# Another order of three weight loads, and a later load of the per-layer inputs, in a two-layer recurrent decoder step on eight cores

## The chip, the cores and the metric

One Trainium2 chip, all 8 cores. Each core runs the same program on its own share of the batch: one prompt of 2048 tokens and 16 samples of one token. The cores exchange nothing. The metric is the device time in microseconds of the slowest core; lower is better.

## What is computed

Layer 0 has two branches that share one input projection: the Griffin branch A (an RG-LRU) and the Mamba-2 branch B (an SSD scan). Their results are concatenated and go through one output projection. Layer 1 is an HGRN2 layer. The reference, cut to layer 0:

```python
def layer_ab(h, p, ...):
    u = rmsnorm(h, norm_w) @ w_in
    a_x, a_gate, b_z, b_xbc, b_dt = jnp.split(u, [...], axis=-1)
    a_xc, new_ac = causal_conv(a_x, s_ac, a_conv_w, a_conv_b)
    a_y, new_ah = rg_lru(a_xc, s_ah, ...)
    a_out = a_y * jax.nn.silu(a_gate)
    xbc, new_bc = causal_conv(b_xbc, s_bc, b_conv_w, b_conv_b)
    xbc = jax.nn.silu(xbc)
    bx, bb, bcm = jnp.split(xbc, [D_B, D_B + G_B * N_B], axis=-1)
    ...
    y, new_bs = ssd_scan(bx4, dt, a_neg, bb, bcm, s_bs)
    y = (y + b_d[:, None] * bx4) * jax.nn.silu(b_z)
    ...                                  # RMSNorm over groups gives b_out
    mix = jnp.concatenate([a_out, b_out], axis=-1) @ w_out
    h = h + mix
    h = per_layer_embed(h, p, ple_w, ple_g)   # h + sigmoid(h @ w_gate) * (p @ w_proj)
```

## The kernel before

The prompt is worked off in two passes (`ps` 0 and 1) of 1024 tokens. A pass goes through branch A (projections, convolutions, gates, recurrence), branch B (the SSD scan in 8 chunks of 128 tokens and 2 groups, and the output projection), a seam with the per-layer embedding, layer 1 by heads, and a second seam. Activations stay in on-chip memory the whole time. Inside a pass nothing is scheduled at run time: the tables `ORDER[...]` list for each engine and stage the steps in the order of issue, and semaphores tie the engines together. `enter(engine, ("a", ps))` makes an engine wait until all engines have ended branch A of that pass.

**Weights.** They stream from HBM into a ring `wb` of 8 parts, cast from f32 to bf16. Every load is one DMA that GpSimd issues at L2597. A block of 1024 x 512 takes 2 parts. `FIXED` gives the place of each block of layer 0: parts 4 and 5 hold the B-C weights `b_bc` and after them the first output block `("ab_out", 0)`; parts 6 and 7 hold `a_x` 0, `a_x` 1 and then the first gate block `("b_z", 0)`; parts 0 and 1 hold `b_x` 0, `b_x` 1 and then the second gate block `("b_z", 1)`; parts 2 and 3 hold `a_g` 0, `a_g` 1 and then the second output block `("ab_out", 1)`. `weight_order()` gives the order of issue. Before a load GpSimd waits for `w_free` of the block that it overwrites, which TensorE gives with its last product on it; for `b_bc` that is the step `bxb.7` of branch A. GpSimd issues in order, so a load also waits for all loads ahead of it.

In pass 0 GpSimd has nothing but these loads in branch A. In pass 1 it also works off 16 of the 32 sample units of the SSD state (`su.16` to `su.31`, `sample_unit`, L2605 to L2616, with VectorE's sum of each at L2097); its table `('a', 1, 'pool')` puts the loads between the units as `ld.k`, and `A_USED[k]` names the block that must be used up for that step.

**TensorE around the change.** Branch A ends with the last convolutions (L987). Branch B begins in pass 0 with `z.0 xt.0 zb.0 seg.0 xt.1 dec.0 seg.1 yo.0 op.0 opb.0 op.1 ...`: `z` (L1138) and `zb` (L1144) are the SiLU gate's two halves, on `b_z` 0 and 1; `yo` is L1170; `op` and `opb` (both L1050) are the two halves of one output block of 128 features, 16 matmuls together, and `op.0` to `op.3` read `("ab_out", 0)`, `op.4` to `op.7` read `("ab_out", 1)`. In pass 1 it begins `xt.0 z.0 zb.0 dec.0 yo.0 seg.0 xt.1 op.0 opb.0`. The sums of `op` are added into the residual by VectorE (L2201). VectorE also builds the diagonal `dI` (L2267) at the start of branch B.

**SyncE.** After branch A it loads the norm weights `wbn` (L2781) and at once the per-layer inputs `pin_b` (`load_p`, L2689, 1 MB); then it waits for the end of branch B. TensorE transposes `pin_b` in the steps `pt.0` and `pt.1` at L1244, late in branch B.

Of the kernel before, what the change touches and what calls it, by code (L numbers as in the profile page):

```python
# [179 lines left out]
def weight_order():  # L180

    out = []
    for ps in range(2):
        out += [("a_x", 0, ps), ("b_x", 0, ps), ("a_g", 0, ps), ("b_bc", 0, ps), ("a_x", 1, ps), ("a_g", 1, ps), ("b_x", 1, ps)]
        out += [("b_z", 0, ps), ("b_z", 1, ps), ("ab_out", 0, ps), ("ab_out", 1, ps), ("ab_out", 2, ps), ("ab_out", 3, ps)]
        out += [("ple_g", 0, ps), ("ple_p", 0, ps), ("ple_g", 1, ps)]
        for p in range(8):
            if p == 5:
                out += [("c_out", 0, ps), ("c_out", 1, ps)]
            out += [("c_v", p, ps), ("c_g", p, ps), ("c_f", p, ps), ("c_q", p, ps)]  # L190
        out += [("c_out", 2, ps), ("c_out", 3, ps)]
        out += [("ple_g", 2, ps), ("ple_p", 1, ps), ("ple_g", 3, ps)]
    return out
# [35 lines left out]
def weight_ring(order, size):  # L229

    at, held, out = 0, [-1] * RING, []
    for i, key in enumerate(order):
# [13 lines left out]

A_USED = (("a_x", 0), ("a_g", 0), ("a_x", 1), ("b_x", 1))

ORDER = {
# [252 lines left out]
def write_program(counts):  # L504
# [5 lines left out]
    with ExitStack() as es:  # L510
        pe, act, dve = Engine(nc.tensor), Engine(nc.scalar), Engine(nc.vector)
        pool, sp = Engine(nc.gpsimd), Engine(nc.sync)
        sems = {}

        def signal(engine, name, step=1):
            s = Signal(nc, es, counts, engine, name, step)
            sems[name] = s.sem
            signals.append(s)
            return s
# [209 lines left out]
        def weight_here(key):  # L729
            return w_in[PLACES[WPOS[key]][0]].at(key)  # L730
# [7 lines left out]
        def end_of(name, phase):  # L738
# [28 lines left out]
        a_dv, a_x, a_sq, a_nrm = (signal(act, n) for n in ("a_dv", "a_x", "a_sq", "a_nrm"))  # L767
# [5 lines left out]
        a_v, a_f, a_q, a_g, a_ln, a_sce, a_e1, a_em, a_kt, a_osq, a_hn, a_rs = (  # L773
            signal(act, n) for n in ("a_v", "a_f", "a_q", "a_g", "a_ln", "a_sce", "a_e1", "a_em", "a_kt", "a_osq", "a_hn", "a_rs"))
# [1801 lines left out]
        def pool_program():  # L2576
# [11 lines left out]
            def load_weights(used):  # L2588

                nonlocal done  # L2590
                while done < len(WEIGHTS) and all(j <= used for j in PLACES[done][1]):
                    key = WEIGHTS[done]
                    W, row0, kc, col0, n = weight_source(D, key[0], key[1])
                    for j in PLACES[done][1]:
                        pool.wait_ge(*marks.at("w_free", WEIGHTS[j]))
                    src = W[row0:row0 + 128 * kc, :].rearrange("(k p) f -> p k f", p=128)[:, :, col0:col0 + n]
                    G.dma_start(out=weight(key), in_=src).then_inc(*w_in[PLACES[done][0]].up(key))  # L2597
                    done += 1
# [35 lines left out]
            for st, k in a_order(1, "pool"):  # L2634
                if st == "su":
                    sample_unit(k)
                else:
                    load_weights(WPOS[(*A_USED[k], 1)])
            load_weights(WPOS[("ple_g", 1, 1)])
# [16 lines left out]
        def sync_program():  # L2656
# [25 lines left out]
            def load_x(ps):  # L2682
                for g in range(2):
                    r0 = ps * TH + g * 512
                    Q.dma_start(out=xin[g][:], in_=D["xp"][r0:r0 + 512, :].rearrange("(j p) f -> p j f", p=128)).then_inc(*x_in[g].up(ps))

            def load_p(ps, layer):
                r0 = ps * TH
                Q.dma_start(out=pin[layer][:], in_=D["pp"][layer, r0:r0 + TH, :].rearrange("(j p) f -> p j f", p=128)).then_inc(*p_in.up(ps, layer))  # L2689
# [31 lines left out]
            def ssd_late():  # L2721
                for u in range(2):
                    sp.wait_ge(*p_out.at("c_out", 0, 1, 3, u))
                sp.wait_ge(*y_out[2].at(0, 5))
                ssd_units(LATE_S, 32)

            def layer_c(ps):
                if ps == 0:
                    ssd_first()
                    sp.wait_ge(*d_kt.at(ps, 14))  # L2730
                    load_p(ps, 1)
                if ps == 1:
                    for h in range(16):
                        for u in range(2):
                            if h > 0:
                                sp.wait_ge(*hS_out[u].at(h - 1))
                                sp.wait_ge(*a_hs.at("c", h - 1, u))
                            Q.dma_start(out=hs_S[:, 8 * u:8 * u + 8, :], in_=D["sc"][8 * u:8 * u + 8, h, :, :].rearrange("b k v -> k b v")).then_inc(*hS_in[u].up(h))
                        if h == 14:
                            sp.wait_ge(*d_kt.at(ps, 14))  # L2740
                            sp.wait_ge(*p_hs.at("k", 14))
                            load_p(ps, 1)
                        for u in range(2):
                            sp.wait_ge(*d_hs.at("S", h, u))
                            Q.dma_start(out=O["cs"][8 * u:8 * u + 8, h, :, :].rearrange("b k v -> k b v"), in_=hs_S[:, 8 * u:8 * u + 8, :]).then_inc(*hS_out[u].up(h))

            def store(ps):
                for j in range(NCH):
                    r0 = ps * TH + j * 128
                    sp.wait_ge(*d_y.at(ps, j))  # L2750
                    Q.dma_start(out=O["y_p"][r0:r0 + 128, :], in_=yo[j % 3][:]).then_inc(*y_out[j % 3].up(ps, j))
# [25 lines left out]
            for ps in range(2):  # L2777
                if ps == 1:
                    ssd_late()
                enter(sp, ("a", ps))  # L2780
                Q.dma_start(out=wbn[:], in_=D["b_norm_w"].rearrange("(o h) -> o h", o=1).partition_broadcast(128)).then_inc(*wn_in.up(ps))  # L2781
                load_p(ps, 0)
                enter(sp, ("b", ps))
                if ps == 1:
                    Q.dma_start(out=psn[:], in_=D["psm"][0]).then_inc(*ps_in.up(0))
                layer_c(ps)
                enter(sp, ("c", ps))
                Q.dma_start(out=wnf[:], in_=D["norm_f"].rearrange("(o h) -> o h", o=1).partition_broadcast(128)).then_inc(*wf_in.up(ps))
                if ps == 0:
                    load_x(1)  # L2790
                else:
                    Q.dma_start(out=psn[:], in_=D["psm"][1]).then_inc(*ps_in.up(1))
                    rows()
                store(ps)
                ended("sp", ("s", ps, 1))
            last()

        def enter(engine, phase):

            for name in ("pe", "act", "dve", "sp", "pool"):  # L2800
                engine.wait_ge(*end_of(name, phase))
# [3 lines left out]
        vector_program()  # L2805
        pool_program()
        sync_program()
    return nc

# [72 lines left out]
```

## Time and profile before

| | |
|---|---|
| median of 3 runs | 1747.49 us (1741.35 to 1822.93) |
| profiled execution | 1739.5 us |
| its span, slowest core (core 0) | 1738.4 us |
| spans of the 8 cores | 1707.3 to 1738.4 us |
| TensorE busy, core 0 | 1523.3 us, 88% |
| VectorE busy | 1234.8 us, 71% |
| ScalarE busy | 1154.3 us, 66% |
| GpSimd busy | 317.1 us, 18% |
| chain that ended last | TensorE 54%, DMA 13%, ScalarE 11%, VectorE 11%, issue 9% |

In the trace PE is TensorE's matmuls, PEld its weight loads, DVE VectorE, ACT ScalarE, POOL GpSimd, SPq SyncE's DMA issues. Starts are in us from the span's start. A row may merge several like instructions (x16); its duration is from the first start to the last end. In square brackets stands the idle time before the row and what ended it. Pass 0's branch B begins near 198 us, pass 1's near 1008 us.

### The profile page before, as it was taken

The numbers are of one execution on the slowest core, as the hardware profiler recorded it, in microseconds if no ns is written. First come the engines' busy times: TensorE is split into PE (matmuls) and PEld (weight loads), VectorE is DVE, ScalarE is ACT, GpSimd is POOL, SyncE is SP. The second block draws the span as 40 slices with busy tenths as digits, with TensorE's granted clock in tenths as the row PEclk, the third lists the DMA queues.
The fourth block names the chain that finished last, engine by engine and source line by source line (L and its number), as shares of the span: only waits on it lengthen the run. The fifth ranks groups of instructions, "written<-read, shape, count | busy, mean of one in ns | idle before, by whom it ended". The sixth has DMA issues, their size and how long they took to land.

```text
span 1738.4 us, 32148 instructions; the slowest of 8 cores (1707.3 to 1738.4 us)
## 1 busy us (share of the span) xinstructions
PE 1523.3 (88%) x10791; PEld 853.2 (49%) x10970; DVE 1234.8 (71%) x1916; ACT 1154.3 (66%) x1799; POOL 317.1 (18%) x265
## 2 busy tenths in 40 slices
PE   5999798899989999789689989989888889988598
PEld 4444354544655555445334445544555455545355
DVE  4666569847888767846677878946777786868556
ACT  4788739837878667736467848846777775668424
POOL 1000000023343314200365410011212011111000
PEclk8999999989999999899899999989999999989699
DMA  9223721166585455665446371065766577654633
GB/s 195 37 32 43 116 43 26 26 109 79 69 123 101 66 64 92 127 158 108 106 96 124 71 139 26 2 100 71 123 121 121 122 145 134 97 126 100 131 65 114
DMA packets 230869, 162.97 MB, mean 94 GB/s; under 512 B 8547, under 2 KB 222863, under 8 KB 230646
## 3 DMA queue, kind: packets, MB, share of 16 engines
q0 software_dynamic: 114448, 80.26, 35.0%
q1 hardware_dynamic: 116262, 80.66, 16.8%
q8 instruction: 92, 1.51, 0.4%
q14 instruction: 67, 0.55, 0.1%
HBM read 205.65 MB, written 35.82 MB: 139 GB/s over the span
## 4 chain that ended last, share of the span: by engine, by line
PE 54%; DMA 13%; ACT 11%; DVE 11%; issue 9%; POOL 2%; DVEq 0%; ACTq 0%; SPq 0%; POOLq 0%; another core or an unknown queue 0%
PE pb L868 19%; PE pb L1050 6%; PE pb L1260 5%; PE pb L1200 4%; PE pb L1389 4%; DMA hs_S<-sc 3%; DMA cs<-hs_S 3%; DMA wb<-ab_w_in 3%; DMA wb<-ab_w_out 2%; PE pb L987 2%; PE pb L858 2%; PE pb L1018 1%; ACT L63 1%; DMA y_p<-yo 1%; DVE c_U L2505 1%
## 5 line engine op out<-in xcount | busy, mean ns | idle before, releaser
L868 PE MATMUL pb<-xnT,wb 128*128 128x512 bf16 x2349 | 555.8, 388 | 34.7 <-DVE hs_S L2492 8.0
L868 PEld LDWEIGHTS pb<-xnT,wb 128*128 128x128 bf16 x2432 | 236.0, 99 | 309.4 <-issue 58.8
L63 ACT ACT_TABLE_LOAD x179 | 229.7, 1283 | 3.1
L1050 PE MATMUL pb<-mixT,wb 128*128 128x512 bf16 x497 | 116.0, 385 | 10.4 <-DMA wb<-ab_w_out 7.4
L1389 PE MATMUL pb<-wb,xnT 128*128 128x256 bf16 x1024 | 119.6, 273 | 4.9 <-ACT rstd L1569 1.5
L1260 PE MATMUL pb<-xnT,wb 128*128 128x512 bf16 x499 | 119.3, 379 | 0.8
L1200 PE MATMUL pb<-mixT,wb 128*128 128x512 bf16 x459 | 108.4, 391 | 8.3 <-DVE mixT L2543 4.0
L1389 PEld LDWEIGHTS pb<-wb,xnT 128*128 128x128 bf16 x1024 | 99.7, 98 | 24.0 <-issue 7.2
L2597 POOL DMA_DIRECT2D wb<-c_w_in x64 | 57.0, 896 | 262.1 <-PE pb L858 108.8
L1826 ACT ACTIVATE plesg<-pb 128x512 f32<-128x512 f32 x64 | 37.9, 595 | 91.3 <-PE pb L1260 82.4
L2505 DVE SCALAR_TENSOR_TENSOR c_U<-c_U,c_sce,pb 128x128 f32<-128x128 f32 x224 | 77.7, 347 | 24.4 <-DVE c_U L2505 1.4
L2645 POOL TENSOR_TENSOR hs_S<-hs_S,hs_eg 128x1024 f32<-128x1024 f32 x16 | 37.9, 2370 | 274.8 <-ACT hs_eg L1916 189.2
L2443 DVE TENSOR_TENSOR_SCAN c_B<-onesF,c_g 128x1024 f32<-128x1024 f32 x32 | 73.1, 2285 | 20.7 <-ACT c_g L1893 20.7
L1050 PEld LDWEIGHTS pb<-mixT,wb 128*128 128x128 bf16 x512 | 50.0, 99 | 68.4 <-issue 13.6
L2218 DVE TENSOR_TENSOR hT<-hT,pb 128x1024 f32<-128x1024 f32 x32 | 38.9, 1218 | 56.0 <-PE pb L1200 55.8
L1200 PEld LDWEIGHTS pb<-mixT,wb 128*128 128x128 bf16 x470 | 46.5, 100 | 63.8 <-issue 16.0
L1260 PEld LDWEIGHTS pb<-xnT,wb 128*128 128x128 bf16 x512 | 49.5, 98 | 56.5 <-issue 0.3
L2201 DVE TENSOR_TENSOR hT<-hT,pb 128x1024 f32<-128x1024 f32 x32 | 39.0, 1218 | 40.5 <-PE pb L1050 40.5
L2492 DVE TENSOR_TENSOR hs_S<-hs_S,pb 128x1024 f32<-128x1024 f32 x32 | 38.6, 1218 | 39.2 <-ACT hs_S L1947 21.1
L2347 DVE TENSOR_TENSOR plesg<-plesg,pb 128x512 f32<-128x512 f32 x64 | 43.7, 683 | 29.4 <-ACT plesg L1826 23.4
L1795 ACT CAST xnT<-hT 128x1024 bf16<-128x1024 f32 x32 | 33.2, 1043 | 43.6 <-DVE hT L2218 43.5
L2597 POOL DMA_DIRECT2D wb<-ple_gate x8 | 7.2, 904 | 300.6 <-PE pb L1144 158.5
(339 smaller groups left out, 3280.1 us busy)
## 6 DMA issues: line engine op xcount, KB each, us to landing
wb<-c_w_in POOLq DMA_DIRECT2D x64, 512.0 KB, 10.5
wb<-ab_w_in POOLq DMA_DIRECT2D x18, 1024.0 KB, 12.5
hs_S<-sc SPq DMA_DIRECT2D x32, 512.0 KB, 5.6
cs<-hs_S SPq DMA_DIRECT2D x32, 512.0 KB, 4.9
xin<-xp SPq DMA_DIRECT2D x4, 2048.0 KB, 13.2
wb<-ab_w_out POOLq DMA_DIRECT2D x8, 1024.0 KB, 13.2
wb<-ple_gate POOLq DMA_DIRECT2D x8, 1024.0 KB, 8.7
wb<-c_w_out POOLq DMA_DIRECT2D x8, 1024.0 KB, 10.3
```

Source lines behind the costliest of these rows:

```text
L63: self.engine.preload_act_table_set(self.plan[n])
L868: i = T.matmul(pb[:, 512 * u:512 * u + 512], lhsT=wt[:, kc, fcol:fcol + 128], rhs=xnT[:, kc, 512 * u:512 * u + 512], start=kc == 0, stop=k ...
L1050: i = T.matmul(pb[:, t0:t0 + 512], lhsT=w[:, k, (c % 4) * 128:(c % 4) * 128 + 128], rhs=mixT[:, slots[k], t0:t0 + 512], start=k == 0, stop ...
L1200: i = T.matmul(pb[:, 512 * c:512 * c + 512], lhsT=w[:, k, f0:f0 + 128], rhs=mixT[:, slot(k), 512 * u:512 * u + 512], start=k == 0, stop=k ...
L1260: i = T.matmul(pb, lhsT=weight(key)[:, kc, (c % 4) * 128:(c % 4 + 1) * 128], rhs=xnT[:, kc, 512 * u:512 * u + 512], start=kc == 0, stop=kc ...
L1389: i = T.matmul(pb[:, j * 256:(j + 1) * 256], lhsT=xnT[:, kc, t0:t0 + 128], rhs=wv[:, kc, :], start=kc == 0, stop=kc == 7)
L2201: V.tensor_tensor(out=hT[:, c, 0:TH], in0=hT[:, c, 0:TH], in1=pb, op=ALU.add).then_inc(*d_out.up(name, ps, half, c))
L2218: V.tensor_tensor(out=h2, in0=h2, in1=pb.rearrange("p (c t) -> p c t", t=512), op=ALU.add).then_inc(*d_out.up(name, ps, 1, c2, u))
L2347: V.tensor_tensor(out=plesg[c % 2][:], in0=plesg[c % 2][:], in1=pb, op=ALU.mult).then_inc(*d_ple.up(ps, layer, u, c, 0))
L2443: V.tensor_tensor_scan(out=c_B[s][:], data0=onesF[:, 0:1].to_broadcast([128, TH]), data1=c_g[s][:, 0:TH], initial=0.0, op0=ALU.mult, op1=A ...
L2505: V.scalar_tensor_tensor(out=c_U[:, j, :], in0=c_U[:, j - 1, :] if j else Sc[:, h, :], scalar=c_sce[s][:, j:j + 1], in1=pb[:, j * 128:(j + ...
L2597: G.dma_start(out=weight(key), in_=src).then_inc(*w_in[PLACES[done][0]].up(key))
```

## The change

Three edits, and their counterpart in GpSimd's table for pass 1.

```diff
 def weight_order():
-        out += [("b_z", 0, ps), ("b_z", 1, ps), ("ab_out", 0, ps), ("ab_out", 1, ps), ("ab_out", 2, ps), ("ab_out", 3, ps)]
+        out += [("ab_out", 0, ps), ("b_z", 0, ps), ("b_z", 1, ps), ("ab_out", 1, ps), ("ab_out", 2, ps), ("ab_out", 3, ps)]
...
-A_USED = (("a_x", 0), ("a_g", 0), ("a_x", 1), ("b_x", 1))
+A_USED = (("a_x", 0), ("a_g", 0), ("b_bc", 0), ("a_x", 1), ("b_x", 1))
...
     ('a', 1, 'pool'): (
-        "su.16 su.17 su.18 su.19 su.20 ld.0 su.21 su.22 su.23 su.24 su.25 ld.1 su.26 su.27 su.28 ld.2 su.29 su.30 ld.3 su.31"),
+        "su.16 su.17 su.18 su.19 su.20 ld.0 su.21 su.22 su.23 su.24 su.25 ld.1 su.26 su.27 ld.2 su.28 ld.3 su.29 su.30 ld.4 su.31"),
...
                 Q.dma_start(out=wbn[:], in_=D["b_norm_w"].rearrange("(o h) -> o h", o=1).partition_broadcast(128)).then_inc(*wn_in.up(ps))
+                sp.wait_ge(*weight_here(("ab_out", 1, ps)))
                 load_p(ps, 0)
```

The first output block's load stands ahead of both gate blocks' loads in GpSimd's queue, in both passes. The ring places stay as they are. The load of the per-layer inputs waits on SyncE until the second output block has landed.

GpSimd's instructions in pass 0, of before (-) and of the change (+). `wb<-ab_w_in` are blocks of the input projection (`a_x`, `a_g`, `b_x`, `b_z`), `wb<-ab_w_out` the output blocks; the names in brackets are the signals waited for: `p_bx` comes from TensorE's products on the `b_x` and `b_bc` blocks, `p_ax` and `p_ag` from those on `a_x` and `a_g`.

```order
 L2597 DMA wb<-ab_w_in 128x8x512 [waits p_ag]
 L2597 DMA wb<-ab_w_in 128x8x512 [waits p_bx]
-L2597 DMA wb<-ab_w_in 128x8x512 [waits p_ax]
-L2597 DMA wb<-ab_w_in 128x8x512 [waits p_bx]
-L2597 DMA wb<-ab_w_out 128x8x512
+L2597 DMA wb<-ab_w_out 128x8x512 [waits p_bx]
+L2597 DMA wb<-ab_w_in 128x8x512 [waits p_ax]
+L2597 DMA wb<-ab_w_in 128x8x512 [waits p_bx]
 L2597 DMA wb<-ab_w_out 128x8x512 [waits p_ag]
 L2597 DMA wb<-ab_w_out 128x8x512 [waits p_out] x2
```

The output block went from the third place to the first, with a wait of its own for the B-C products.

GpSimd in pass 1, between the last operation of sample unit 27 (`late_S_196`) and the first of unit 28 (`late_S_195`):

```order
 L2612 TENSOR_TENSOR late_S_196<-late_S_196,late_W 128x512 [waits l_smp]
 L2616 TENSOR_TENSOR late_W<-late_S_196,s_Cb 128x512 [waits l_smp]
+L2597 DMA wb<-ab_w_out 128x8x512 [waits p_bx]
 L2605 TENSOR_TENSOR late_S_195<-late_S_195,s_dx 128x512 [waits sS_in0]
 L2609 TENSOR_TENSOR late_W<-late_Bb,s_dx 128x512 [waits bc_in,d_smp]
```

The output block's load stands there now, 13 instructions ahead of its old place, where the second gate block and the second output block are left. The load of the first gate block still stands between units 28 and 29.

SyncE in pass 1 (pass 0 likewise), from the last store of a sample state to the loads of layer 1; `w_in2` is the landing of a load into part 2 of the ring:

```order
 L2714 DMA bss<-late_S_196 128x4x128 [waits l_smp]
 L2781 DMA wbn<-b_norm_w 128x1024 [waits p_bcv,a_ag,d_smp]
-L2689 DMA pin_b<-pp 128x8x256
-L2785 DMA psn<-psm 16x256 [waits p_yt,a_yt,d_yn]
+L2689 DMA pin_b<-pp 128x8x256 [waits w_in2]
+L2786 DMA psn<-psm 16x256 [waits p_yt,a_yt,d_yn]
 L2738 DMA hs_S<-sc 128x8x128 x2
 L2745 DMA cs<-hs_S 128x8x128 x2
```

Nothing changed places; `pin_b` got a wait. On TensorE, VectorE and ScalarE every instruction keeps its place.

## Rows read from the trace of the kernel before

**Rows 1.** Cores' view: span and mean granted clock of cores 0, 5 and 7.
```profile
core 0: 1738.4 us, clock 0.954
...
core 5: 1736.1 us, clock 0.957
...
core 7: 1736.6 us, clock 0.956
```

**Rows 2.** Timeline of GpSimd, core 0, pass 0: start, duration, instruction, [idle before].
```profile
190.63 0.87 POOL L2597 DMA_DIRECT2D wb<-ab_w_in  x1 [15.06 <-PE pb L858]
191.49 0.88 POOL L2597 DMA_DIRECT2D wb<-ab_w_out  x1
194.28 0.87 POOL L2597 DMA_DIRECT2D wb<-ab_w_out  x1 [1.91 <-PE pb L858]
```

**Rows 3.** Timeline of TensorE, core 0, pass 0, 142 to 237 us.
```profile
142.29 0.35 PE L858 MATMUL pb<-xnT,wb 128*128 128x16 bf16 x8
...
203.94 2.65 PE L1144 MATMUL pb<-wb,xnT 128*128 128x512 bf16 x7 [3.03 <-DMA wb<-ab_w_in]
...
210.80 0.38 PE L1170 MATMUL pb<-Sb,xbcT 128*128 128x512 bf16 x1
216.09 2.29 PE L1050 MATMUL pb<-mixT,wb 128*128 128x512 bf16 x5 [4.91 <-DMA wb<-ab_w_out]
...
229.13 0.38 PE L1154 MATMUL pb<-xdt,btm 128*128 128x512 bf16 x1
...
236.46 3.40 PE L1050 MATMUL pb<-mixT,wb 128*128 128x512 bf16 x15
```

**Rows 4.** The same of core 5, 205 to 230 us.
```profile
205.31 1.89 PE L1144 MATMUL pb<-wb,xnT 128*128 128x512 bf16 x8 [2.47 <-DMA wb<-ab_w_in]
...
210.71 0.38 PE L1170 MATMUL pb<-Sb,xbcT 128*128 128x512 bf16 x1
216.24 13.22 PE L1050 MATMUL pb<-mixT,wb 128*128 128x512 bf16 x48 [5.15 <-DMA wb<-ab_w_out]
```

**Rows 5.** DMA issues near 125, 175, 190 and 194 us: KB, us to landing.
```profile
wb<-ab_w_in POOLq DMA_DIRECT2D x1, 1024.0 KB, 11.9
...
wb<-ab_w_in POOLq DMA_DIRECT2D x1, 1024.0 KB, 11.0
...
wb<-ab_w_in POOLq DMA_DIRECT2D x1, 1024.0 KB, 13.0
...
wb<-ab_w_out POOLq DMA_DIRECT2D x1, 1024.0 KB, 28.3
```

**Rows 6.** Timeline of TensorE, first output block in pass 0, cores 1 and 7.
```profile
211.05 10.52 PE L1050 MATMUL pb<-mixT,wb 128*128 128x512 bf16 x48 [3.52 <-DMA wb<-ab_w_out]
...
213.56 11.88 PE L1050 MATMUL pb<-mixT,wb 128*128 128x512 bf16 x48 [3.17 <-DMA wb<-ab_w_out]
```

**Rows 7.** Timeline of TensorE, pass 1: core 0 twice, then cores 5 and 7.
```profile
949.26 10.52 PE L868 MATMUL pb<-xnT,wb 128*128 128x512 bf16 x47
...
1017.41 3.40 PE L1050 MATMUL pb<-mixT,wb 128*128 128x512 bf16 x15 [2.52 <-DMA wb<-ab_w_out]
...
1014.88 3.61 PE L1050 MATMUL pb<-mixT,wb 128*128 128x512 bf16 x16 [0.26 <-DMA wb<-ab_w_out]
...
1014.27 3.61 PE L1050 MATMUL pb<-mixT,wb 128*128 128x512 bf16 x16 [1.60 <-DMA wb<-ab_w_out]
```

**Rows 8.** Timeline of VectorE, core 0, pass 0: its first addition of an output block.
```profile
222.49 1.22 DVE L2201 TENSOR_TENSOR hT<-hT,pb 128x1024 f32<-128x1024 f32 x1 [7.66 <-PE pb L1050]
```

**Rows 9.** Timeline of GpSimd, core 0, pass 1: the first operations of sample unit 28.
```profile
957.89 1.81 POOL L2605 TENSOR_TENSOR late_S<-late_S,s_dx 128x512 f32<-128x512 f32 x1 [7.32 <-DMA late_S<-sbs]
964.02 1.04 POOL L2609 TENSOR_TENSOR late_W<-late_Bb,s_dx 128x512 f32<-128x512 f32 x1 [4.32 <-DVE s_yT L2097]
```

**Rows 10.** The instructions on `pin_b`: count, duration in ns min/median/max, first and last start.
```profile
L1244 PE MATMUL pb<-identF,pin_b x32: 272/305/421, 331.4 to 1141.1; 128*128 128x128 f32 x32
```

**Rows 11.** Stretch 165 to 190 us: length, PE, PEld, DVE, ACT, POOL busy, clock, DMA, GB/s.
```profile
165.00:190.00 25.00, 24.52 (x148) 11.61 (x152) 15.50 (x48) 22.25 (x34) 0.87 (x1) 1.00 0.34 43
```

## The prediction

> **What bounds the kernel now.** I read the cores' view first, since the time is that of the slowest core. Core 0 sets the profiled span, 1738.4 us; cores 7 and 5 follow at 1736.6 and 1736.1 [rows 1], so a gain must come on all three. The profiled time of 1739.5 us lies 1.1 above that span. Then the page: TensorE is busy 88% of the span, and the chain that ended last is mostly its matmuls, so a stall of TensorE is on the path wherever VectorE has not run ahead of it. The stretch to look at is the seam between branch A and branch B, once per pass, because that is where the two weight loads in question are needed.
>
> GpSimd's timeline shows the loads as they go out in pass 0: the second gate block at 190.63 us, the first output block right behind it at 191.49, the second output block at 194.28 [rows 2]. TensorE's timeline shows who waits [rows 3]: `zb` (L1144) starts at 203.94 after 3.03 us without its gate weights, and `op` (L1050) at 216.09 after 4.91 us without the first output block. That block stood behind a load it has nothing to do with: its ring part was free when the last B-C product ended at about 142.5 us (row 142.29), 49 us before the load was issued. In pass 1 `op` waits 2.52 us for the same block [rows 7].
>
> **The output block's load, pass 0.** It moves ahead of both gate loads and will be issued at about 143 us. A 1 MB load lands 11.0 to 13.0 us after its issue where it is first in its queue [rows 5], so by about 156 us, some 50 us before `op` asks. The wait of 4.91 us goes to nothing. The issue itself (0.88 us of GpSimd, [rows 2]) costs nothing: GpSimd has only these loads in pass 0 and waits for TensorE between them.
>
> Behind the wait core 0 also ran slow. Its 48 matmuls from 216.09 last until 229.13, 13.04 us [rows 3]; core 1, which waited 3.52 us, ran the same 48 in 10.52 at the full 2.4 GHz [rows 6], so the last one's tail aside about 10.4 from start to next start. The difference, 2.7 us, is the half clock (1.2 GHz) after the idle time, and goes with it. Core 5: 5.15 us of wait and 13.22 against 10.52 [rows 4, 6], again 2.7. Core 7: 3.17 and 11.88, so 1.4 [rows 6]. Sum for `op`, pass 0: core 0 7.6, core 5 7.85, core 7 4.6 us.
>
> Is something else late next? `op` takes PSUM banks that ScalarE and VectorE empty; by the same order the second and third block need VectorE's first addition, and VectorE was idle 7.66 us before it at 222.49, waiting for TensorE [rows 8]. The second output block landed 28.3 us after 194.28 [rows 5], at 222.6. Its first user now starts at 236.46 [rows 3]. With core 0's whole shift in pass 0 (10.2 us, below) that becomes 226.3: still 3.7 us to spare even if the block landed as late as now, and its load will be second in the queue instead of third. I cost this at nothing; it is the next wait if the shift exceeds 13.9 us.
>
> **The gate block, pass 0.** Its load keeps its place in time (it waits for the last `b_x` product) but has one load fewer behind it, and the per-layer inputs (1 MB, until now started at about 201 us) stay out of its way. Bounds: it landed 13.0 us after issue; with a single load close behind it the row at 125 us gives 11.9, alone the row at 175 us gives 11.0 [rows 5]. So 0 to 2.0 us of the 3.03 go; I take 11.9, the nearest case, so 1.1. On core 0 there is a second part: from `zb` to the product at L1170 it took 6.86 us, core 5 took 5.40 for the same rows after a gap of 2.47 us [rows 3, 4]. With core 0's gap down to 1.9 the clock should stay at 2.4 GHz: 1.5 us more. Core 0 2.6, cores 5 and 7 1.1.
>
> The Trainium skill bears on this (DMA: Bandwidth & Descriptors, section Issuing engines are not separate DMA queues): transfers started by different engines run on the same 16 DMA engines and interleave. By that rule a SyncE load held back does free bandwidth for GpSimd's, and the lower landing time is the likelier one. That would make the term 2.0 instead of 1.1.
>
> **Pass 1.** The output block's load is issued between two sample units, after unit 27, and must wait for the B-C product. TensorE's 47 matmuls from 949.26 hold that product as the 33rd to the 40th or so, done near 958 [rows 7]. GpSimd had been idle 7.32 us before 957.89 for that unit's state to land, and after the first operation it was idle another 4.32 us for VectorE [rows 9]. So the wait falls into idle time, the 0.9 us of issue is covered by the 4.32, and without that cover it would cost 0.9 plus however much the B-C product is late. The load lands near 970, 40 us early. What goes: 2.52 us on core 0, 1.60 on core 7, 0.26 on core 5 [rows 7]; no half clock followed there (core 0's 15 matmuls took 3.40). TensorE had finished all that stands ahead of `op` at 1017.41 - 2.52 = 1014.9; that its bank is empty so soon after is the order's promise, and core 5, which waited only 0.26 us for the weights there, waited for nothing else. So all of it goes.
>
> **The per-layer inputs' wait** (SyncE, both passes). The load moves from just after phase A's end to the landing of the second output block, some 10 to 20 us later. Queued behind it on SyncE is only the wait for the end of branch B. TensorE first reads these inputs at 331.4 us [rows 10], over 100 us later. Cost nothing; the other queue, GpSimd's, is not touched.
>
> **The sum.** Core 0: 7.6 + 2.6 + 2.5 = 12.7, so 1725.7. Core 5: 7.85 + 1.1 + 0.3 = 9.2, so 1726.9. Core 7: 4.6 + 1.1 + 1.6 = 7.3, so 1729.3. Core 7 becomes the slowest and the gain is 9.1 us, 0.5%: 1730.4 in the profiled execution. It should reach the end, since everything behind (ring, banks, state loads) waits for events and not for a fixed time. The median shown, 1747.49, is 8.0 above the profiled execution and the lowest 1.9 above; less 9.1 these give 1738.4 and 1732.3. I predict 1734.
>
> **Rivals.** *The time is only moved* (0.18). After the start, branch B is tied to VectorE, and the first gates of SSD might hold TensorE where the weights did. For it: VectorE builds `dI` and the first masks in just these microseconds. Against: its 7.66 us idle before 222.49 [rows 8]. If the shift shrank to pass 0's slack, 0 to 3 us would be left: 1738 to 1747.
>
> *Slower than before* (0.07): in pass 1 GpSimd stands at the output block's load while its sample units wait behind it. The end of branch A hangs on the last of these, since branch B may begin on ScalarE and VectorE only when the last unit's sum is done. Here the product is done as the unit's state lands, so the stall is about 0.9 us of a slack of 4.32. It decides from the point where the product is more than 3.4 us later against GpSimd's units than here, or where the 1 MB transfer delays the units' state loads as much; to turn the sum it must be over 12 us late. Say 15: then the time is 1743. Against it: both queues follow the same TensorE products on every core.
>
> *A denser TensorE stream is clocked down* (0.02). Over 165 to 190 us TensorE is busy 24.52 of 25 us at a granted clock of 1.00 [rows 11], while the other cores run the same stage, so nothing here shows it. If the 48 matmuls ran at 13/16 of the clock, 10.4 would become 12.8, and the gain would shrink by 2.4 us: 1736. The Trainium skill (TensorE: Matmul & The Clock Gate, section Part 1) says that a peak-current limit takes a die to 13/16 once three cores run dense matmuls; the trace's row disagrees for this load.
>
> *The change does not do what it says* (0.01): the loads stand in another order by the program, so only the landing could fail it.
>
> **How the numbers follow.** 0.72 for the forecast, whose own bounds are the gate term (0 to 2 us) and which of the shown runs it stands beside: 1726 to 1742. The range goes on to the moved-time case at the median, 1748. A measurement of this kernel can tell about 2% (35 us) from no change; 13 us is the most that core 0 could gain, so none of the cases reaches faster by 2%, and only something I have not seen reaches slower: 0.01 and 0.02, within 2% 0.97.
>
> **What would show it.** Right: the output block's load near 143 us and near 958 us in GpSimd's timeline; no wait of `op` for its weights in either pass on any core; 48 matmuls in about 10.5 us; `zb` waiting 1 to 2 us; `pin_b` issued after the second output block's landing; the phase end of pass 1 still set by the last sample unit. Wrong: a new wait of `op` for a PSUM bank or of L1170 for ScalarE; GpSimd idle for TensorE ahead of unit 28 for more than 8 us; a granted clock under 1.00 in 205 to 230 us.

## The result, and the profile after

The changed kernel takes 1739.15 us (median of 20 runs) against 1746.41 us for the kernel before (20 runs). The ratio is 0.996, with a 95% interval of 0.9947 to 0.9973: 7.0 us less, 4.7 to 9.3. Both medians hold some slow runs, in which the cores of one die show a lower granted clock; the ratio is of the other runs alone. The profiled execution took 1742.34 us.

In the cores' view of that execution core 0 has left the last place, and core 4 ends last:

```profile
core 0: 1729.5 us, clock 0.960
...
core 4: 1741.3 us, clock 0.954
core 5: 1732.7 us, clock 0.957
...
core 7: 1733.4 us, clock 0.957
```

[Rows 1] had 1738.4, 1736.1 and 1736.6 us for cores 0, 5 and 7. All three are shorter, by 8.9, 3.4 and 3.2 us. Core 4 was one of the short ones before and is now the longest. The last section comes back to that.

GpSimd's timeline, core 0, pass 0 (start, duration, instruction, idle before), against [rows 2]:

```profile
141.87 0.87 POOL L2597 DMA_DIRECT2D wb<-ab_w_out  x1 [15.92 <-PE pb L858]
173.39 0.87 POOL L2597 DMA_DIRECT2D wb<-ab_w_in  x1 [30.65 <-PE pb L858]
189.33 0.87 POOL L2597 DMA_DIRECT2D wb<-ab_w_in  x1 [15.07 <-PE pb L858]
192.98 0.87 POOL L2597 DMA_DIRECT2D wb<-ab_w_out  x1 [2.78 <-PE pb L858]
```

The first output block goes out 49.6 us sooner, and only the second one follows the second gate block. TensorE's timeline, core 0, pass 0, against [rows 3]:

```profile
202.96 3.06 PE L1144 MATMUL pb<-wb,xnT 128*128 128x512 bf16 x7 [3.32 <-DMA wb<-ab_w_in]
...
209.53 0.38 PE L1170 MATMUL pb<-Sb,xbcT 128*128 128x512 bf16 x1
209.75 10.52 PE L1050 MATMUL pb<-mixT,wb 128*128 128x512 bf16 x47
220.11 0.38 PE L1154 MATMUL pb<-xdt,btm 128*128 128x512 bf16 x1
```

The L1050 row has no bracket any more: `op` starts as soon as L1170 is through, and its matmuls run at 2.4 GHz. From 209.75 to 220.11 they take 10.4 us where 216.09 to 229.13 were 13.0. But `zb` still waits, 3.32 us. TensorE's timelines of cores 7 and 5 read the same way, against [rows 4, 6]:

```profile
205.92 1.89 PE L1144 MATMUL pb<-wb,xnT 128*128 128x512 bf16 x8 [2.74 <-DMA wb<-ab_w_in]
...
211.53 10.52 PE L1050 MATMUL pb<-mixT,wb 128*128 128x512 bf16 x48
```

```profile
203.46 1.89 PE L1144 MATMUL pb<-wb,xnT 128*128 128x512 bf16 x8 [2.48 <-DMA wb<-ab_w_in]
...
209.07 10.52 PE L1050 MATMUL pb<-mixT,wb 128*128 128x512 bf16 x48
```

The DMA view, core 0, shows why `zb` waits: the issues near 142, 189 and 193 us, each with KB and us to landing, against [rows 5]:

```profile
wb<-ab_w_out POOLq DMA_DIRECT2D x1, 1024.0 KB, 11.3
...
wb<-ab_w_in POOLq DMA_DIRECT2D x1, 1024.0 KB, 13.1
...
wb<-ab_w_out POOLq DMA_DIRECT2D x1, 1024.0 KB, 18.2
```

The gate block lands as late as before, 13.1 against 13.0 us. What did get quicker is the second output block, 18.2 against 28.3.

SyncE's queue on the same core shows the load of the per-layer inputs, in the kernel before and in the changed one:

```profile
201.34 0.68 SPq L2689 DMA_DIRECT2D pin_b<-pp  x1
```

```profile
211.26 0.40 SPq L2689 DMA_DIRECT2D pin_b<-pp  x1
```

It waits for the second output block (192.98 + 18.2 = 211.2 us), as written. Before, it had started only 2.3 us ahead of the gate block's landing (190.63 + 13.0 = 203.6 us), so it shared just the end of that transfer.

Pass 1, core 0. GpSimd's timeline around sample unit 28, against [rows 9]:

```profile
944.49 0.94 POOL L2597 DMA_DIRECT2D wb<-ab_w_out  x1 [8.11 <-PE pb L868]
947.75 1.60 POOL L2605 TENSOR_TENSOR late_S<-late_S,s_dx 128x512 f32<-128x512 f32 x1 [2.32 <-DMA late_S<-sbs]
949.32 1.03 POOL L2609 TENSOR_TENSOR late_W<-late_Bb,s_dx 128x512 f32<-128x512 f32 x1
```

The load waits for the B-C product, and the 4.32 us in which L2609 used to wait for VectorE are gone: the stall has used them up. TensorE's timeline at pass 1's branch B, against [rows 7], shows no wait of `op`:

```profile
999.89 0.38 PE L1170 MATMUL pb<-Sb,xbcT 128*128 128x512 bf16 x1
1001.97 3.40 PE L1050 MATMUL pb<-mixT,wb 128*128 128x512 bf16 x15
```

On the page, the group of `op` summed up (busy, mean ns, idle before it) went from 10.4 us idle, 7.4 of it for weights (on core 0, then the slowest), to this (on core 4, now the slowest):

```profile
L1050 PE MATMUL pb<-mixT,wb 128*128 128x512 bf16 x512 | 117.1, 383 | 2.2 <-ACT c_sgate L1859 1.6
```

### The profile page after: what moved, and what is told of

The parts are those of the page before. It is cut to its first block, busy times and chain, and to the rows that moved or that the text cites. A ratio compares the mean times of both kernels' runs of the same rounds, so it can differ in the third digit from the quotient of the medians.

```text
span 1741.3 us, 32331 instructions; the slowest of 8 cores (1704.0 to 1741.3 us)
## 1 busy us (share of the span) xinstructions
PE 1542.8 (89%) x10970; PEld 854.9 (49%) x10970; DVE 1240.2 (71%) x1916; ACT 1155.4 (66%) x1799; POOL 317.3 (18%) x265
## 4 chain that ended last, share of the span: by engine, by line
PE 56%; DVE 12%; ACT 11%; issue 10%; DMA 8%; POOL 1%; SPq 1%; DVEq 0%; ACTq 0%; POOLq 0%
PE pb L868 19%; PE pb L1050 6%; PE pb L1260 5%; PE pb L1200 5%; PE pb L1389 4%; DMA cs<-hs_S 2%; DMA hs_S<-sc 2%; PE pb L858 2%; PE pb L987 2%; DVE c_U L2505 2%; DVE c_B L2443 1%; PE pb L1018 1%; DMA wb<-ab_w_in 1%; DMA y_p<-yo 1%; ACT L63 1%
## 5 line engine op out<-in xcount | busy, mean ns | idle before, releaser
L868 PE MATMUL pb<-xnT,wb 128*128 128x512 bf16 x2432 | 568.8, 387 | 32.0 <-DVE hs_S L2492 14.2
L1389 PE MATMUL pb<-wb,xnT 128*128 128x256 bf16 x1024 | 123.4, 278 | 4.9 <-ACT rstd L1569 1.5
L1260 PE MATMUL pb<-xnT,wb 128*128 128x512 bf16 x512 | 120.9, 379 | 0.0
L1050 PE MATMUL pb<-mixT,wb 128*128 128x512 bf16 x512 | 117.1, 383 | 2.2 <-ACT c_sgate L1859 1.6
L2505 DVE SCALAR_TENSOR_TENSOR c_U<-c_U,c_sce,pb 128x128 f32<-128x128 f32 x224 | 77.7, 347 | 24.4 <-DVE c_U L2505 1.4
L1050 PEld LDWEIGHTS pb<-mixT,wb 128*128 128x128 bf16 x512 | 49.8, 99 | 60.6 <-issue 5.1
L2218 DVE TENSOR_TENSOR hT<-hT,pb 128x1024 f32<-128x1024 f32 x32 | 38.9, 1220 | 55.3 <-PE pb L1200 55.1
L1260 PEld LDWEIGHTS pb<-xnT,wb 128*128 128x128 bf16 x512 | 49.6, 98 | 56.5 <-issue 0.3
L2478 DVE TENSOR_TENSOR c_kt<-c_sg,c_g 128x1024 bf16<-128x1024 f32 x32 | 41.4, 1293 | 29.7 <-ACT c_g L1930 29.5
## 6 DMA issues: line engine op xcount, KB each, us to landing
xin<-xp SPq DMA_DIRECT2D x4, 2048.0 KB, 15.8
wb<-ab_w_out POOLq DMA_DIRECT2D x8, 1024.0 KB, 10.1
```

What stands on the lines that cost most here:

```text
L868: i = T.matmul(pb[:, 512 * u:512 * u + 512], lhsT=wt[:, kc, fcol:fcol + 128], rhs=xnT[:, kc, 512 * u:512 * u + 512], start=kc == 0, stop=k ...
L1050: i = T.matmul(pb[:, t0:t0 + 512], lhsT=w[:, k, (c % 4) * 128:(c % 4) * 128 + 128], rhs=mixT[:, slots[k], t0:t0 + 512], start=k == 0, stop ...
L1260: i = T.matmul(pb, lhsT=weight(key)[:, kc, (c % 4) * 128:(c % 4 + 1) * 128], rhs=xnT[:, kc, 512 * u:512 * u + 512], start=kc == 0, stop=kc ...
L1389: i = T.matmul(pb[:, j * 256:(j + 1) * 256], lhsT=xnT[:, kc, t0:t0 + 128], rhs=wv[:, kc, :], start=kc == 0, stop=kc == 7)
L2218: V.tensor_tensor(out=h2, in0=h2, in1=pb.rearrange("p (c t) -> p c t", t=512), op=ALU.add).then_inc(*d_out.up(name, ps, 1, c2, u))
L2478: V.tensor_tensor(out=c_kt[s][:], in0=c_sg[s][:, 0:TH], in1=c_g[s][:, 0:TH], op=ALU.mult).then_inc(*d_kt.up(ps, h))
```

## The experiments

Ratios are to the kernel before, measured beside each kernel; 0.001 is 1.7 us. Beside them I use one table, worked out from TensorE's timelines: for each core the time from the first gate product (L1138) to the first product of `op` (L1050) in either pass, from there to the end of pass 0's branch B (the first L1260, in the seam behind it), and layer 1 of pass 1 (from the first L1260 of that pass to the first of its last seam). Each entry is the median of the 8 cores of one profiled execution, in us.

| kernel | ratio, 95% interval | to `op`, pass 0 | to the end of B, pass 0 | to `op`, pass 1 | layer 1, pass 1 |
|---|---|---|---|---|---|
| before | 1 | 13.2 | 145.8 | 6.5 | 518.6 |
| changed, first | 0.9960, 0.9947 to 0.9973 | 9.9 | 145.0 | 6.2 | 523.6 |
| changed, second | 0.9951, 0.9933 to 0.9969 | 9.3 | 145.1 | 6.2 | 515.1 |
| changed, third | 0.9973, 0.9949 to 0.9997 | 8.6 | 144.1 | 6.2 | 519.5 |
| changed, fourth | 0.9940, 0.9920 to 0.9960 | 9.5 | 143.4 | 6.2 | 520.5 |
| new order, no wait on SyncE | 0.9965, 0.9944 to 0.9986 | 9.3 | 143.4 | 6.2 | 516.8 |
| wait on SyncE alone | 0.9982, 0.9967 to 0.9996 | 12.1 | 146.2 | 6.2 | 517.8 |
| new order in pass 0 only | 0.9948, 0.9927 to 0.9968 | 8.6 | 143.4 | 6.4 | 519.3 |
| new order in pass 1 only | 0.9978, 0.9962 to 0.9993 | 13.0 | 145.4 | 6.2 | 521.7 |
| norm weights held back too | 0.9958, 0.9937 to 0.9979 | 9.1 | 144.7 | 6.2 | 518.2 |
| gate block alone, both passes | 0.9994, 0.9975 to 1.0014 | 8.7 | 144.9 | 11.0 | 520.9 |
| gate block alone, pass 0 | 0.9959, 0.9943 to 0.9975 | 8.6 | 144.7 | 6.2 | 516.2 |
| the same, again | 0.9955, 0.9927 to 0.9983 | 8.6 | 144.8 | 6.2 | 517.1 |
| output block later | 1.0120, 1.0091 to 1.0148 | 22.1 | 147.4 | 15.1 | 514.7 |

**The changed kernel again**, three times, without an edit. The first question was whether layer 1, 5 us longer in the profile after than in that of before, takes back part of the gain.

> The changed kernel once more, to see what of its layer 1 is its own. T1 (the waits of op for its weights are taken out of the path, one for one): the ratio to before is 0.993 to 0.997, about 8 us. T2 (part is given back in layer 1): from the end of branch B to the end of layer 1 in pass 1 the median of the cores stands at 523 us again, 5 us above the 518.5 of before. If that stretch is spread between executions, it lands anywhere between 512 and 526 and op still waits for nothing. The gate block's landing on core 0 is 13.1 us again under both, which is 0 of the 1.1 us that I had counted.

Measured: 0.9951, and layer 1 at 515.1 us, with `op` waiting for weights on no core.

> The changed kernel on the same chip as the two others of this call, for comparison. T1: ratio 0.994 to 0.997; op waits for weights on no core in either pass, and the stretch from the end of branch B to the end of layer 1 in pass 1 has a median of 512 to 524 us over the cores. T2 (a give-back in layer 1): that median is 522 us or more again, and the ratio is 0.997 or more.

Measured: 0.9973 and 519.5 us.

> The changed kernel beside it. T1: ratio to before 0.994 to 0.997; the stretch from the first gate product to the first output product in pass 0 takes 8.5 us on the cores whose gate block lands in 8 to 9 us and 9.5 to 12.5 us where it takes 11 to 13.

Measured: 0.994; to `op` it took 8.6 us on cores 0 and 3, whose gate block landed in 7.9 and 9.6 us, 9.3 on core 7 (11.6 us) and up to 11.7 on core 2 (12.4 us). Layer 1 was 523.6, 515.1, 519.5 and 520.5 us in four executions of the same kernel, 519.7 on average against 518.6 in the one of before. So its length is spread, not an answer to the change. A give-back of 1 or 2 us can't be excluded by these numbers. The core that ended last was 4, 2, 7 and 6 in turn: a core's number holds no role from one execution to the next. What does hold is told in the last section.

**The new order without the wait on SyncE.**

```diff
                 Q.dma_start(out=wbn[:], ...)
-                sp.wait_ge(*weight_here(("ab_out", 1, ps)))
                 load_p(ps, 0)
```

> The new order of the three weight loads alone; the per-layer inputs load right after branch A as before. T1: all of the gain is the order's, so the time is that of the changed kernel within 1.5 us; the second output block lands some 25 us after its issue instead of 18, near 218 us, and its first user at about 226 us waits for nothing. T3 (the held-back load of the per-layer inputs matters): 2 us or more of the gain is gone, and the gate block lands later than the changed kernel's 13.1 us on core 0.

Measured: 0.9965, 2.4 us above the changed kernel beside it (0.9951), with overlapping intervals. By that number alone T3's "2 us or more" could stand, but its other half does not: the gate block landed in 8.2 to 12.6 us (mean of 8 cores 10.8; 10.8 too over the 32 landings of the changed kernel's four executions). So the transfer of the per-layer inputs, which meets only its last 2 us or so, does not delay it by an amount that shows. The second output block landed in 19.3 us on core 0 against 18.2, not in the 25 that I had expected, and in 15.0 once the norm weights stand back as well (below). The order carries the gain: 6.1 of the 8.5 us measured beside it, by the two ratios.

**The wait on SyncE alone**, in the kernel before.

```diff
+                sp.wait_ge(*weight_here(("ab_out", 1, ps)))
                 load_p(ps, 0)
```

> The kernel before with the per-layer inputs' load held back alone. T1: op still waits for its weights on cores 0, 5 and 7, since the first output block stands third in the queue, but the transfer beside it is gone: it may land 1 to 3 us sooner, so the wait of 4.9 us on core 0 shrinks to 2 to 4 us and the time falls by 0 to 3 us. T3: the first output block lands as early as the wait asks for, by 211 us, and half of the gain or more is there, 4 us or more.

Measured: 0.9982, 3.1 us faster (0.7 to 5.7). The first output block, third in its queue, landed in 19.8 us on core 0 (24.4 us before), and `op` waited 0.33 us there, less than the 2 to 4 I had expected. TensorE's timeline on cores 3 and 7 of this kernel shows that others still wait:

```profile
214.73 13.11 PE L1050 MATMUL pb<-mixT,wb 128*128 128x512 bf16 x48 [4.21 <-DMA wb<-ab_w_out]
```

```profile
209.61 12.21 PE L1050 MATMUL pb<-mixT,wb 128*128 128x512 bf16 x48 [3.47 <-DMA wb<-ab_w_out]
```

So the wait on SyncE has a small worth of its own in the old order. The likely reason is that it takes a transfer from beside the block that `op` waits for: the longest landing of that block on the 8 cores is 20.9 us here and 24.4 before, and the way to `op` is 1.1 us shorter in the table. In the new order that block is long there, and the worth is within the intervals.

**The new order in one pass only.** Pass 0, then pass 1, both with the wait on SyncE.

```diff
-        out += [("ab_out", 0, ps), ("b_z", 0, ps), ("b_z", 1, ps), ("ab_out", 1, ps), ...]
+        gates = [("b_z", 0, ps), ("b_z", 1, ps)]
+        out += [("ab_out", 0, ps)] + gates if ps == 0 else gates + [("ab_out", 0, ps)]
+        out += [("ab_out", 1, ps), ...]
-A_USED = (("a_x", 0), ("a_g", 0), ("b_bc", 0), ("a_x", 1), ("b_x", 1))
+A_USED = (("a_x", 0), ("a_g", 0), ("a_x", 1), ("b_x", 1))
```

(with GpSimd's table for pass 1 as before; the second kernel has `if ps == 1` and keeps the new table)

> The changed kernel with the new order of loads in pass 0 only; pass 1 has the order of before. T1: pass 0's share is what the trace gives it, 4.6 to 7.9 us of wait and half clock, pass 1's is 0.3 to 2.5 us, so the time stands 0.3 to 2.5 us above the changed kernel's and 5 to 7 us under that of before. T2 (layer 1 of pass 1 is longer because pass 1's order moved GpSimd's units and state loads): the stretch from the end of branch B to the end of layer 1 in pass 1 falls back by 5 us and the time is 2 us or more under the changed kernel's.

> The changed kernel with the new order of loads in pass 1 only; pass 0 has the order of before, and both passes hold the per-layer inputs back. Against the run with that hold alone (ratio 0.998) it has pass 1's order more. T1: its gain is pass 1's wait of op, 0 to 2.5 us on the core that ends last, so the ratio is 0.996 to 0.998, and op waits 2 to 4 us in pass 0 and nothing in pass 1. If the order in pass 1 costs as much as it gives (its load stands between two sample units), the ratio is 0.998 or more.

Measured: pass 0 alone 0.9948, the changed kernel beside it 0.9951; pass 1 alone 0.9978, the wait on SyncE alone 0.9982, but measured at another time. By time, then, all that can be told is pass 0's part, and pass 1's is smaller than these intervals. The trace shows it where the order is old. TensorE's timeline in pass 1 of the kernel with the new order in pass 0, cores 3 and 4 (L1052 is the `op` line there):

```profile
1007.52 6.53 PE L1052 MATMUL pb<-mixT,wb 128*128 128x512 bf16 x16 [3.18 <-DMA wb<-ab_w_out]
```

```profile
1008.28 5.06 PE L1052 MATMUL pb<-mixT,wb 128*128 128x512 bf16 x16 [4.81 <-DMA wb<-ab_w_out]
```

These 16 matmuls take 3.61 us at full clock [rows 7]; here they take 6.53 and 5.06. The granted clock is 0.54 from 1007.5 to 1014.0 us on core 3 and 0.71 from 1008.28 to 1013.34 on core 4, so on these cores half clock stands behind the wait in pass 1 too. No such row exists in the nine profiles with the new order in pass 1 in which GpSimd is not held back there for the gate block.

**The same wait made longer.** The kernel before, with the output block behind the second one.

```diff
-        out += [("b_z", 0, ps), ("b_z", 1, ps), ("ab_out", 0, ps), ("ab_out", 1, ps), ...]
+        out += [("b_z", 0, ps), ("b_z", 1, ps), ("ab_out", 1, ps), ("ab_out", 0, ps), ...]
...
-            load_weights(WPOS[("ab_out", 1, 0)])
+            load_weights(WPOS[("ab_out", 0, 0)])
```

The second edit belongs to the first. GpSimd issues the loads up to the named one and then waits for the end of branch B. With the second output block named there, the first would stay behind that wait, and the program would stand still for ever.

> The kernel before with the first output block's load behind the second's instead of ahead of it: the same wait, made longer. In pass 0 the block is issued some 3.7 us later and lands near 220 to 224 us on core 0, so op stands 5 to 8 us longer there; in pass 1 some 5 to 9 us longer. T1 (what op waits reaches the end one for one): 10 to 16 us slower than before, ratio 1.006 to 1.009, and the end of branch B in pass 0 comes as much later as op starts later. T2 (a shift of this size is absorbed by what follows): 0 to 5 us slower, ratio under 1.003.

Measured: 1.012, 20.9 us slower (15.8 to 25.8). The dose was larger than I had worked out, since cores that had not waited before now wait as well. TensorE's timeline of cores 6 and 0 in pass 0:

```profile
219.58 13.27 PE L1050 MATMUL pb<-mixT,wb 128*128 128x512 bf16 x48 [14.66 <-DMA wb<-ab_w_out]
```

```profile
217.22 12.70 PE L1050 MATMUL pb<-mixT,wb 128*128 128x512 bf16 x48 [11.55 <-DMA wb<-ab_w_out]
```

By the table the way to `op` grew by 8.8 us in pass 0 and 8.6 in pass 1; what lies behind, half clock included, by 1.6 in pass 0 and 2.5 in pass 1 (144.6 us from `op` to the end of branch B where before had 142.1). That is 21.5 us, and 20.9 were measured (15.8 to 25.8). Within that interval a wait of `op` reaches the end one for one. Read the other way, taking one away should give back its own length: the same table has 3.9, 1.4 and 0.3 us less for the changed kernel (the mean of its four rows against the row of before), together 5.6 of the 7.0 us measured.

**The norm weights held back too.** They load from SyncE near 200 us, while the gate block is still in flight.

```diff
-                Q.dma_start(out=wbn[:], ...)
                 sp.wait_ge(*weight_here(("ab_out", 1, ps)))
+                Q.dma_start(out=wbn[:], ...)
                 load_p(ps, 0)
```

> The changed kernel with the norm weights' load (0.5 MB, SyncE, near 200 us, while the second gate block is still in flight) held back until the second output block has landed, as the per-layer inputs are. If transfers that start late in its flight set the gate block's landing: it comes 1 to 2 us sooner on the cores where it takes 12 to 13 us, zb waits 0.5 to 2 us and the time falls by 1 to 2 us. If the landing is set by what the other cores fetch, it is 12 to 13 us as before on most cores, and the time is that of the changed kernel within 1.5 us.

Measured: 0.9958; the gate block in 8.0 to 12.8 us, mean 10.6. `zb` waits 2.67 us on core 0, between the 3.32 and 1.32 of the changed kernel's first two profiles, and the time shows no change.

**The gate block with nothing behind it.**

```diff
                     key = WEIGHTS[done]
+                    if key[:2] == ("ab_out", 1):
+                        pool.wait_ge(*weight_here(("b_z", 1, key[2])))
```

> The changed kernel with GpSimd standing at the second output block's load until the second gate block has landed, so that nothing is behind the gate block in its queue. My prediction's step (a load close behind costs the gate block 1 to 2 us): it lands in 11.0 us or less on the slow cores instead of 11 to 13, and zb's wait shrinks by 1 to 2 us. The rival (the loads behind do not matter): landings stay spread from 8 to 13 us as in the changed kernel. The second output block then starts near 202 us and lands near 214, ahead of its first use at about 220, so op waits for nothing and the time is that of the changed kernel, or 1 to 2 us less under the first.

Measured: 0.9994, so most of the gain is lost, though in pass 0 it comes near what was asked: 8.1 to 11.8 us to land, and 8.6 to 9.5 us to `op`. The loss is in pass 1. GpSimd's timeline on core 2:

```profile
989.54 0.94 POOL L2599 DMA_DIRECT2D wb<-ab_w_in  x1 [4.26 <-PE pb L868]
999.04 0.87 POOL L2599 DMA_DIRECT2D wb<-ab_w_out  x1 [8.56 <-DMA wb<-ab_w_in]
999.93 1.07 POOL L2607 TENSOR_TENSOR late_S<-late_S,s_dx 128x512 f32<-128x512 f32 x1
```

The last sample unit stands behind that wait. VectorE needs its product for the sum, and ScalarE and TensorE follow (timelines of the three engines, same core):

```profile
1004.96 0.69 DVE L2097 TENSOR_REDUCE s_yT<-late_W 128x4 f32<-128x512 f32 x1 [3.81 <-POOL late_W L2618]
```

```profile
1005.79 0.62 ACT L1741 CAST Sb<-Sssm 128x512 bf16<-128x512 f32 x1 [7.02 <-DVE s_yT L2097]
```

```profile
1006.56 0.38 PE L1170 MATMUL pb<-Sb,xbcT 128*128 128x512 bf16 x1 [3.25 <-ACT Sb L1741]
```

From the first gate product to `op` it takes 9.7 to 13.7 us, where the changed kernel has 6.1 to 6.4 (once 7.9, in 32 cores' readings). This is the mechanism of my slower rival, at another load: here it has a price, 4.8 us in the median up to `op` and 1.6 behind it (143.6 us to the end of branch B where the changed kernel has 142.0), and it decides the time.

**The same in pass 0 only** (`if key == ("ab_out", 1, 0)`), twice.

> The changed kernel with GpSimd held at the second output block's load until the second gate block has landed, in pass 0 only. The run that did it in both passes had branch B's first output product 8.6 to 9.4 us after its first gate product in pass 0 on every core (8.5 to 12.4 in the changed kernel), and lost 4 to 7 us in pass 1, where the last sample unit stands behind that wait on GpSimd. T1: pass 1's loss is gone and pass 0's 0.5 to 3 us remain, so it beats the changed kernel by 0.5 to 3 us, ratio 0.993 to 0.996 to before. Rival (the loss in pass 1 had another cause, or pass 0's gain is taken back): at or above the changed kernel's time in this call.

> The changed kernel with GpSimd held until the second gate block has landed, in pass 0 only, once more beside the changed kernel, since the last call left the two 2.4 us apart with intervals that overlap. T1: branch B's first output product stands 8.6 us after its first gate product on every core again, and the time is 1 to 3 us under the changed kernel's in this call. If the difference was chance it is between -1 and +1 us now.

Measured: 0.9959 beside 0.9973 for the changed kernel the first time, 0.9955 beside 0.994 the second. TensorE's timeline on core 7 (first time) is as hoped, with 0.34 us of wait for the gate block:

```profile
202.20 1.89 PE L1144 MATMUL pb<-wb,xnT 128*128 128x512 bf16 x8 [0.34 <-DMA wb<-ab_w_in]
...
208.21 10.52 PE L1050 MATMUL pb<-mixT,wb 128*128 128x512 bf16 x48 [0.23 <-ACT Ee L1754]
```

Over the three profiles with the gate block alone in pass 0, the 24 landings have a mean of 9.8 us against 10.8 over the changed kernel's 32, and the way to `op` one of 8.7 us against 9.6. The difference lies in the landings over 10 us: they average 10.8 us alone (10.1 to 11.8) and 12.1 in the changed kernel (10.9 to 13.1). The 0.9 us to `op` is too small for the times, which put this version once 2.4 us under and once 2.6 us over the changed kernel. It can't be called better.

## Why the prediction was right, and where it was not

I predicted 1734 us (1726 to 1748), a gain of 9.1 us, "within 2%" at 0.97. The median is 1739.15, the gain 7.0 us (4.7 to 9.3). The step on the gate block failed, and so did the sum core by core.

**The output block's load, pass 0** ("the wait of 4.91 us goes to nothing", half clock 2.7): right. On core 0 `op` starts 6.3 us earlier, of which 1.3 were there already at the first gate product (L1138 at 197.4 us instead of 198.7) and are not the order's, and the 48 matmuls take 2.7 less. Nothing took the wait's place: the second output block's first user starts at 227.44 us, 16 us after the landing at 211.2. The shift is handed on in full. In VectorE's timeline the norm of branch B at L2332 (245.95 us before) stands 9.0 us earlier, as do its seven additions from 225.94 us on:

```profile
236.93 0.74 DVE L2332 SCALAR_TENSOR_TENSOR ynb<-yy,ssq,wbn 128x512 bf16<-128x512 f32 x1
```

The granted clock, which I had named as a sign of the opposite if under 1.00 in 205 to 230 us, reads 0.98 there. The stretches of core 0 (length, PE, PEld, DVE, ACT, POOL busy, clock, DMA, GB/s) place it in `zb`'s slow start, not in `op`:

```profile
203.00:206.00 3.00, 3.00 (x8) 1.08 (x8) 0.00 (x0) 0.00 (x0) 0.00 (x0) 0.54 1.17 128
206.00:230.00 24.00, 23.82 (x232) 13.67 (x233) 16.70 (x36) 11.15 (x19) 0.87 (x1) 1.00 0.39 86
```

**The gate block, pass 0** ("I take 11.9, the nearest case, so 1.1", on core 0 2.6 with the clock): this step failed. It was worth 0: 13.1 us to land on core 0, waits of 3.32, 2.74 and 2.48 us where 3.03, 2.36 and 2.47 stood, and core 0's half clock stayed (6.57 us from `zb` to L1170 where 6.86 stood). The mean landing over the 8 cores of before was 10.8 us as well. The landing does depend on a load behind it in the queue, which is what I had built on: with none, its mean falls by 1.0 us. But one load 3.65 us behind costs as much as two, 0.86 and 3.65 us behind. So the row of 11.9 us, with one load 0.86 us behind it some 65 us earlier, did not stand for this case; why not stays open. The other half of the step, SyncE's load out of the way, showed no worth either: it had met only the last 2.3 of the 13.0 us, and the runs with the inputs early and with the norm weights late have the same landings (10.8 and 10.6 us in the mean).

The Trainium skill (DMA: Bandwidth & Descriptors, section Issuing engines are not separate DMA queues) says that transfers started by different engines share the same 16 DMA engines and interleave. Weighed by that rule, I would have made the term 2.0 us and been further off. Where the transfers overlap for long, the traces agree with it: the second output block lands in 19.3, 18.2 and 15.0 us on core 0 with two, one and none of SyncE's loads beside it.

**Pass 1** (2.5, 1.6 and 0.3 us; GpSimd's stall costed at nothing): no run can tell its size by time, and the trace agrees with it. The load stood at 944.49 us on core 0 rather than near 958, because all of branch A came sooner there (the matmuls of 949.26 us start at 935.03), after an idle of 8.11 us, just over the 8 us that I had named as a warning. The slack of 4.32 us was used up entirely where I had charged 0.9 to it. Still nothing follows: VectorE's last sum at 998.30 us waits for nothing, and was at 1010.82 before.

**The wait on SyncE** (costed at nothing): in the new order no run tells its worth from nothing, 2.4 us with overlapping intervals. I had missed that in the old order it is worth 3.1 us alone (0.7 to 5.7).

**The sum and its bearer** ("core 7 becomes the slowest"): this was wrong as a step. I worked out three cores' sums as if the next execution would have the same cores in the same parts. The three sums were 12.7, 9.2 and 7.3 us; the spans of cores 0, 5 and 7 became 8.9, 3.4 and 3.2 shorter, and core 4, 1707.3 us before, came last at 1741.3. Nor can one span be read as the sum: core 0 was 9.0 us ahead at the end of pass 0's branch B, 7.1 at the end of that pass's layer 1, 15.6 at the end of pass 1's branch B and 8.9 at the end, so the stages between differ by more than the terms. The 9.1 us was a difference between two cores, core 0 before and core 7 after, and that it lies within the interval is in part luck. What can be worked out is a typical slow core, and its gain: with the gate term at 0, my own sums would be 10.1, 8.2 and 6.2 us for cores 0, 5 and 7, and the 7.0 us measured lie inside. That such waits reach the end was right, as far as the longer dose shows it.

**The rivals.** *The time is only moved*: no; 9.0 us on core 0 last through branch B, and the dose passes on 20.9 of 21.5. *Slower*: not in this change, where GpSimd's wait ended within its slack, but the run with a second wait in the same queue shows that the path exists and costs 4.8 us in the median. *A lower clock for dense matmuls*: no; the granted clock is 1.00 from 206 to 230 us on core 0, and 1.00 on each of the 8 cores from 208 to 231, where TensorE is busy 22.8 us or more of the 23. *The change does not do what it says*: no; `op` waits for its weights on no core in any of the four profiles.

## What to carry to other kernels

In such a ring a load can stand in its queue where its place comes free, and need not stand where its block is used. Here 49 us lay between its place coming free and its issue, and two later-freed loads in front made TensorE wait. Whoever puts a wait into an in-order queue must look in each stage at what stands behind it: the same line cost nothing in pass 0 and 4.8 us or more in pass 1, where a sample unit was behind. And a gain of 7 us is worked out for the kind of core that ends last, not for a numbered one.

## What was not expected of the hardware

The same 1 MB load at the same place takes about 8 us on some cores and 11 to 13 on others of one execution, and which ones changes: 9.0 and 8.0 us on cores 2 and 6 in the first profile of the changed kernel, 8.3 and 8.1 on cores 3 and 6 in the second, 8.0, 8.5, 7.9 and 8.0 on cores 0, 2, 4 and 6 in the third. Neither the load behind it nor SyncE's transfers make this difference: with nothing behind it the landings still run from 7.9 to 11.8 us, and with SyncE's loads held back from 8.0 to 12.8.

Which cores are quick is not by chance. Take the cores in pairs of neighbours, 0 and 1, 2 and 3, 4 and 5, 6 and 7. In the 14 profiles of this case 42 pairs have just one core whose gate block landed in under 10 us, and in all 42 it is the core with the shorter span; both were under 10 us in 2 pairs and neither in 12. In the kernel before, the quick ones were cores 3, 4 and 6, with 8.1, 8.0 and 8.3 us to land and spans 20 to 29 us shorter than their neighbours', and `op` waited at most 1.2 us for weights there. So the waits that this change removes are above all those of the slower core of a pair. Quicker loads may be what makes the span shorter, and what the neighbour fetches at that moment may be what makes a load slow; no run changed it, and both stay open.

The half clock behind a wait did not grow with the wait: 48 matmuls took 13.04 us after 4.91 us of idle time [rows 3], 12.70 after 11.55 and 13.27 after 14.66. Nor does the wait alone decide whether there is one. On core 5 eight matmuls at L1144 took 1.89 us after 2.48 us of idle time, at a granted clock of 1.00; on core 1 of the third profile of the changed kernel they took 3.02 us after 2.00, at 0.60:

```profile
207.10 3.02 PE L1144 MATMUL pb<-wb,xnT 128*128 128x512 bf16 x8 [2.00 <-DMA wb<-ab_w_in]
```
